# Gated linear attention two heads at a time, in pieces between the products of the second projection, whose columns come in another order

## The chip, the cores and the metric

The kernel runs on one core of one Trainium2 chip. Such a core has five engines that run side by side, each on its own list of instructions: TensorE (PE, matrix products), VectorE (DVE), ScalarE (ACT), GpSimd (POOL) and SyncE (SP, which here only issues transfers). They meet at semaphores. Products land in PSUM, eight banks of 128 partitions by 512 fp32 numbers; all else stands in SBUF. The metric is the device time of one execution in microseconds (us).

## What is computed

Two blocks of a small language model follow each other on x of shape (1, 1024, 1024). The first is a bidirectional gated delta rule with windowed attention; the change does not touch it. The second block normalises x, scales and shifts it by a vector computed from a condition c and the 1024 x 6144 matrix w_ada, projects it, runs gated linear attention beside dilated attention, and adds the output projection and a gated feed-forward layer. What the change touches is the projection and this function of it:

```python
def gla_group(q, k, v, log_a, r, norm_g):     # 4 heads, dk 64, dv 128, 16 chunks of 64 tokens
    def step(state, inp):
        qi, ki, vi, gi = inp
        b = jnp.cumsum(gi, axis=-2)
        b_last = b[..., -1, :]
        o_inter = jnp.einsum('bhck,bhkv->bhcv', qi * jnp.exp(b), state)
        diff = b[:, :, :, None, :] - b[:, :, None, :, :]
        decay = jnp.exp(jnp.where(causal[:, :, None], diff, -jnp.inf))
        scores = jnp.einsum('bhik,bhjk,bhijk->bhij', qi, ki, decay)
        o = o_inter + jnp.einsum('bhij,bhjv->bhiv', scores, vi)
        state = state * jnp.exp(b_last)[..., None] + jnp.einsum(
            'bhck,bhcv->bhkv', ki * jnp.exp(b_last[:, :, None, :] - b), vi)
        return state, o
```

The gate log_a is log-sigmoid(16 columns of the projection @ gla_w_gate + bias) / 16. The modulation is `silu(c) @ w_ada + b_ada`, six vectors of 1024.

## The kernel before

The program is a row of blocks with a barrier of all engines between them: project1, delta_and_window, mix_and_project2, linear_attention, dilated_attention, mix_and_hidden_layer. The change touches the third and the fourth.

**mix_and_project2.** After the first block's output projection come the 25 column blocks of the second projection, b = 0 to 24, each 128 columns: blocks 0 and 1 are q of the linear attention (two heads to a block), 2 and 3 k, 4 to 7 v, 8 to 11 the output gate, 12 the 16 columns of the decay gate, 13 to 24 q, k, v of the dilated attention. A block is 48 products of 128x512 (`multiply_block`): 8 slices k of the contraction, for each two halves of the tokens, for each high weights by high operand, high by low, low by high. Weights go through two slots, w_stage, w_hi and w_lo. For block b + 2:

- SP loads w_stage (`load_weights`, L222), once the slot's last contents are split;
- ACT makes w_hi (`split_hi`, L230), once block b is summed;
- DVE makes w_lo (`split_lo`, L238), and PE's block b + 2 waits for it (w_lo_ready).

This document calls ACT's and DVE's turn b of their loops **pass b**: it begins when PE has summed block b and runs while PE multiplies block b + 1. In pass b ACT splits the weights of block b + 2 and copies block b's sums out of PSUM (L1991 into conv_in for blocks 0 to 7 and 12; L1996 into y_tok, which POOL stores to memory, for the others). DVE splits and then does two steps of the modulation, `modulate` (L1534, L1537): a row block of w_ada times a number of c, added to ada_sum. There are 48 steps, 16 of them before block 0, so passes 0 to 15 have two each. w_ada has two buffers, too. SP's list is in one order, written out by hand: weights of block b, then two loads of w_ada, each of which waits until the step that last used its buffer is done, then weights of block b + 1, and so on. After blocks 5, 9, 13 and 17 PE sums ada_sum over partitions (`modulation_sums`, L1547), and the next row of steps (passes 4, 8, 12) waits for that sum.

**linear_attention** is a block of its own for all four heads (q_gla, k_gla, v_gla in conv_in). Gates are summed (L2087), turned into log_sum by ACT and a scan of DVE (L2226). The decay between two tokens of a chunk doesn't factor over the whole chunk; so scores are made at 7 levels. At level lv DVE takes distances (L2248), ACT the exponential (part, L2198), DVE scales queries (L2256), POOL keys (L2074) into pair_qk, PE multiplies 64x64 tiles (L2138) into lvb, and DVE's copy_predicated (L2263) picks those of this level into sc. Each level waits for the last. Keys and values are turned (L2104, L2095), states are updated (PE L2113, DVE L2277), outputs summed (L2159, L2165). Extra products (`keep_busy`, L259) stand before each group of scores.

Of the kernel before, what the change touches and what calls it, by code (L numbers as in the profile page):

```python
# [14 lines left out]
P = 128  # L15
# [122 lines left out]
def build(nc, t):  # L138

    ctx = ExitStack()  # L140
    with ctx:
# [1372 lines left out]
        w_sel = sb("w_sel", [SW_HEADS, 4, P], F32, stM)  # L1514
# [417 lines left out]
        acc_d, _, mix_sync, mix_pool, mix_pe, next_blocks, mix_act, mix_dve = out_projection(  # L1932
            0, "mix1", C1, lambda i: block_of(w_out_v, i), DN_ONW, True, (s_zl, 32), None, NORM1_G, MOD_SC1, MOD_SH1,
            lambda i: block_of(w_in2_v, i), w_sel, 1, 17, stM, "left")
# [4 lines left out]
        N_KEEP, GLR2 = 8, 12  # L1939
        C3 = C2 + 25  # L1940
        STAGED2 = [b for b in range(N_KEEP, 25) if b != GLR2]

        with nc.Block(name="mix_and_project2") as block:
            @block.sync
            def _(sp):
                mix_sync(sp)
                sp.wait_ge(acc_free, C2 + 2)
                sp.dma_start(resid_v, m_resid[:, :, :]).then_inc(s_x1, 16)
                for q in range(2 * KT, 2 * KT + 2):
                    load_ada(sp, q)  # L1950
                for b in range(2, 25):
                    first = b * P if b < GLR2 else GLR_AT if b == GLR2 else AQ_AT + (b - GLR2 - 1) * P
# [8 lines left out]
            @block.gpsimd  # L1961
            def _(pool):
                mix_pool(pool)
                for n, b in enumerate(STAGED2):
                    pool.wait_ge(acc_free, C2 + b + 3)
                    pool.dma_start(scratch2(n), stage[:, n % 4, :]).then_inc(s_stage_sp[n % 4], 16)
                for s in range(4):
                    pool.wait_ge(s_stage_sp[s], 16 * (STAGED0[s] + 4))

            @block.tensor  # L1970
            def _(pe):
                mix_pe(pe)
# [8 lines left out]
            def _(act):  # L1981
                mix_act(act)
                nc.scalar.preload_act_table(ACT.Silu)
                for b in range(25):
                    c = C2 + b
# [3 lines left out]
                    if b < N_KEEP or b == GLR2:  # L1989
                        dst = gates if b == GLR2 else conv_in[:, b, :]  # L1990
                        nc.scalar.activation(dst, src, ACT.Copy).then_inc(acc_free, 1)  # L1991
                        continue
                    n = STAGED2.index(b)
                    if n >= 4:
                        act.wait_ge(s_stage_sp[n % 4], 16 * (STAGED0[n % 4] + n // 4))
# [12 lines left out]
        stM.close()  # L2008

# [961 lines left out]
```

## Time and profile before

| | us |
|---|---|
| time, median of 3 runs | 2368.22 (2359.99 to 2374.12) |
| the profiled execution, its time | 2372.62 |
| its span | 2370.8 |
| PE busy | 2183.7 (92%) |
| DVE busy | 1160.9 (49%) |
| ACT busy | 727.6 (31%) |
| POOL busy | 373.8 (16%) |

In a row of the trace the first number is the start, the second the time from the group's first start to its last end, then engine, line, operation, output and inputs, shapes and count; in brackets the engine's idle time before it and what ended it. L numbers are lines of the kernel before; mix_tb, lvb and the like are banks of PSUM. Starts of dense matmuls lie closer than their durations, since they are pipelined.

### The profile page before, as it was taken

The numbers are of one execution on the slowest core, as the hardware profiler recorded it, in microseconds if no ns is written. First come the engines' busy times: TensorE is split into PE (matmuls) and PEld (weight loads), VectorE is DVE, ScalarE is ACT, GpSimd is POOL, SyncE is SP. The second block draws the span as 40 slices with busy tenths as digits, with TensorE's granted clock in tenths as the row PEclk, the third lists the DMA queues.
The fourth block names the chain that finished last, engine by engine and source line by source line (L and its number), as shares of the span: only waits on it lengthen the run. The fifth ranks groups of instructions, "written<-read, shape, count | busy, mean of one in ns | idle before, by whom it ended". The sixth has DMA issues, their size and how long they took to land. (4 is left out here: it accounts for less than half of the span.)

```text
span 2370.8 us, 33842 instructions
## 1 busy us (share of the span) xinstructions
PE 2183.7 (92%) x14414; PEld 1686.9 (71%) x14414; DVE 1160.9 (49%) x1699; ACT 727.6 (31%) x1265; POOL 373.8 (16%) x305
## 2 busy tenths in 40 slices
PE   7999978899897999999858788899999999999998
PEld 6888864677675778777635354677878878888887
DVE  5772336565755764232176466546443443443343
ACT  4113214233321342111131466445221221221221
POOL 3000013222323741000041221253000000000000
PEclk9999988897976999999968899899999999999999
DMA  5123330000003645454200400321111111111112
GB/s 201 46 65 95 89 129 1 2 2 2 2 2 119 212 129 171 131 162 135 92 10 2 192 1 1 115 80 55 53 41 49 54 34 56 52 38 54 47 38 93
DMA packets 186841, 168.98 MB, mean 71 GB/s; under 512 B 13544, under 2 KB 163900, under 8 KB 186564
## 3 DMA queue, kind: packets, MB, share of 16 engines
q1 hardware_dynamic: 180350, 146.25, 19.8%
q0 software_dynamic: 5360, 19.92, 2.1%
q8 instruction: 114, 1.87, 0.3%
q10 hardware_dynamic: 982, 0.65, 0.1%
q14 instruction: 35, 0.29, 0.0%
HBM read 138.49 MB, written 28.31 MB: 70 GB/s over the span
## 5 line engine op out<-in xcount | busy, mean ns | idle before, releaser
L250 PE MATMUL mix_acc<-mix_hi,w_hi 128*128 128x512 f32 x1040 | 410.1, 394 | 7.4 <-DVE w_lo L238 7.4
L252 PE MATMUL mix_acc<-mix_hi,w_lo 128*128 128x512 f32 x1040 | 408.7, 393 | 0.0
L251 PE MATMUL mix_acc<-m_lo,w_hi 128*128 128x512 f32 x1040 | 408.6, 393 | 0.0
L230 ACT ACTIVATE w_hi<-w_stage 128x1024 fp32r<-128x1024 f32 x154 | 162.6, 1056 | 552.5 <-PE mix_acc L252 197.9
L238 DVE TENSOR_TENSOR w_lo<-w_stage,w_hi 128x1024 fp32r<-128x1024 f32 x154 | 191.9, 1246 | 227.4 <-ACT w_hi L230 227.4
L2887 DVE SCALAR_TENSOR_TENSOR hidden<-mix_acc,hidden_conv,hidden 128x1023 f32<-128x1023 f32 x88 | 112.9, 1282 | 263.5 <-ACT hidden L2836 261.9
L250 PEld LDWEIGHTS mix_acc<-mix_hi,w_hi 128*128 128x128 f32 x1040 | 195.3, 188 | 55.3 <-DVE w_lo L238 11.2
L252 PEld LDWEIGHTS mix_acc<-mix_hi,w_lo 128*128 128x128 f32 x1040 | 195.3, 188 | 45.2
L251 PEld LDWEIGHTS mix_acc<-m_lo,w_hi 128*128 128x128 f32 x1040 | 195.3, 188 | 44.5
L250 PE MATMUL acc<-h_hi,w_hi 128*128 128x512 f32 x400 | 156.8, 392 | 0.9 <-issue 0.9
L252 PE MATMUL acc<-h_hi,w_lo 128*128 128x512 f32 x400 | 155.8, 390 | 0.0
L251 PE MATMUL acc<-h_lo,w_hi 128*128 128x512 f32 x400 | 155.6, 389 | 0.0
L1576 PE MATMUL mix_acc<-mix_hi,w_hi 128*128 128x512 f32 x320 | 129.8, 406 | 3.3 <-DVE m_lo L1869 2.0
L1578 PE MATMUL mix_acc<-mix_hi,w_lo 128*128 128x512 f32 x320 | 126.3, 395 | 0.0
L1577 PE MATMUL mix_acc<-m_lo,w_hi 128*128 128x512 f32 x320 | 126.3, 395 | 0.0
L2836 ACT ACTIVATE hidden<-mix_acc,hidden_conv 128x1024 f32<-128x1024 f32 x44 | 53.1, 1207 | 234.2 <-PE mix_acc L252 233.0
L774 DVE TENSOR_TENSOR raw<-acc,y_tok 128x1024 f32<-128x1024 f32 x27 | 33.1, 1225 | 134.0 <-PE acc L252 127.5
L2901 DVE SCALAR_TENSOR_TENSOR m_resid<-mix_acc,mod,m_resid 128x1024 f32<-128x1024 f32 x26 | 33.4, 1283 | 117.4 <-PE mix_acc L252 96.8
L250 PEld LDWEIGHTS acc<-h_hi,w_hi 128*128 128x128 f32 x400 | 75.1, 188 | 16.1 <-issue 0.9
L252 PEld LDWEIGHTS acc<-h_hi,w_lo 128*128 128x128 f32 x400 | 75.1, 188 | 15.9
L251 PEld LDWEIGHTS acc<-h_lo,w_hi 128*128 128x128 f32 x400 | 75.1, 188 | 15.4
L250 PE MATMUL mix_acc<-a_hi,w_hi 128*128 128x512 f32 x204 | 79.8, 391 | 3.5 <-DVE w_lo L238 3.5
(344 smaller groups left out, 3825.4 us busy)
## 6 DMA issues: line engine op xcount, KB each, us to landing
w_stage<-in_w_in SPq DMA_DIRECT2D x48, 512.0 KB, 5.4
w_ada<-in_w_ada SPq DMA_DIRECT2D x48, 512.0 KB, 4.8
w_stage<-in_w_up SPq DMA_DIRECT2D x44, 512.0 KB, 3.7
w_stage<-in_w_out SPq DMA_DIRECT2D x32, 512.0 KB, 4.2
spill<-y_tok POOLq DMA_DIRECT2D x24, 512.0 KB, 4.5
m_resid<-resid_spill SPq DMA_DIRECT2D x2, 4096.0 KB, 14.5
conv_in<-spill SPq DMA_DIRECT2D x3, 2048.0 KB, 12.3
w_stage<-in_w_down SPq DMA_DIRECT2D x16, 384.0 KB, 3.4
```

Source lines behind the costliest of these rows:

```text
L230: nc.scalar.activation(w_hi[:, slot], w_stage[:, slot], ACT.Copy).then_inc(w_hi_ready, 1)
L238: nc.vector.tensor_tensor(lo, w_stage[:, slot, 0:lo.shape[1]], hi.bitcast(F32), ALU.subtract).then_inc(w_lo_ready, 1)
L250: nc.tensor.matmul(acc[:, h, :], w_hi[:, slot, k, :], hi[:, k, tok], start=k == 0, stop=False)
L251: nc.tensor.matmul(acc[:, h, :], w_hi[:, slot, k, :], lo[:, k, tok], start=False, stop=False)
L252: mm = nc.tensor.matmul(acc[:, h, :], w_lo[:, slot, k, :], hi[:, k, tok], start=False, stop=k == kts - 1)
L774: nc.vector.tensor_tensor(raw[:, c % 2, 2:SEQ + 2], acc[c % 2][:, :, :].rearrange("p a b -> p (a b)"), rs[:, :], ALU.mult).then_inc(acc_fr ...
L1576: nc.tensor.matmul(dst, w_hi[:, slot, k, :], hi[:, k, tok], start=u == 0, stop=False)
L1577: nc.tensor.matmul(dst, w_hi[:, slot, k, :], lo[:, k, tok], start=False, stop=False)
L1578: mm = nc.tensor.matmul(dst, w_lo[:, slot, k, :], hi[:, k, tok], start=False, stop=u == KT - 1)
L2836: nc.scalar.activation(hidden[:, x, gv, :], acc_flat(l), ACT.Identity, bias=hidden_conv[:, 3, up:up + 1], scale=hidden_conv[:, 2, up:up + ...
L2887: nc.vector.scalar_tensor_tensor(dst[:, d:], src[:, :SEQ - d], hidden_conv[:, k, up:up + 1], dst[:, d:], ALU.mult, ALU.add).then_inc(s_tap ...
L2901: nc.vector.scalar_tensor_tensor(m_resid[:, j, :], acc_flat(l), mod[:, MOD_G2 + j:MOD_G2 + j + 1], m_resid[:, j, :], ALU.mult, ALU.add).th ...
```

## The change

The block linear_attention is gone. Its work is done inside mix_and_project2, for heads 0 and 1 (pair p = 0) and then for heads 2 and 3 (p = 1), with tiles of half the size. Its buffers are now laid into ones that are free by then (m_resid, m_tmp, conv_in, the three banks mix_tb).

- The columns come in the order PROJECT2: the output gate first, then the decay gate (b = 4), then q, k and v of pair 0 (b = 5 to 8) and of pair 1 (b = 9 to 12). Blocks 13 to 24 are as before. Blocks 0 to 3 and 13 to 24 are stored to memory.
- Each pair has a base, 8 and 15. Relative time r = b - base on PE; ACT, DVE and POOL do their part of r in pass b - 1, after their split and, on DVE, ahead of the two modulation steps. PE runs its pieces ahead of slice k of block b.
- r = -2: gates, log_sum; -1: k_end, distances of levels 0 and 1; 0, 1, 2: two levels each, turning of keys (1) and values (2); 3: level 6, states from here; 5 and 6: outputs.
- Three loads (gate weights, the scan's reset, the level masks) stand in SP's list ahead of the w_ada loads of block 2. keep_busy is gone from this part. Queries are scaled by 1/8 in ACT's copy of the columns, no more on DVE.

```diff
+        GLR2 = 12
+        PROJECT2 = (8, 9, 10, 11, GLR2, 0, 2, 4, 5, 1, 3, 6, 7, *range(GLR2 + 1, 25))
...
+        BASE = (8, 15)
+        PAIRS = range(2)
...
+                sp.dma_start(w_gate, t["gla_w_gate_2"][0]).then_inc(s_gin, 16)
+                sp.dma_start(reset_gla, t["c_dn"][:, 0:SEQ]).then_inc(s_gin, 16)
+                const_load(sp, "level", s_gin)
                 for q in range(2 * KT, 2 * KT + 2):
                     load_ada(sp, q)
                 for b in range(2, 25):
...
                     load_weights(sp, C2 + b, w_in2_v[:, :, first:first + P], (C2 + b) % 2)
                     for q in range(2 * KT + 2 * b - 2, 2 * KT + 2 * b):
                         if q < ADA_STEPS:
...
             @block.gpsimd
...
+                    if r == -1:
+                        pool.wait_ge(s_gx, 3 * p + 1)
+                        nc.gpsimd.tensor_tensor(k_end, k_end, k_gla[:, p, :], ALU.mult).then_inc(s_ke, 1)
+                        keys(p, 0)
+                    if r in (0, 1):
+                        keys(p, 2 * r + 1)
+                        keys(p, 2 * r + 2)
...
             @block.tensor
...
+                def turn_keys(p, j):
+
+                    pe.wait_ge(s_ke, p + 1)
+                    if p or j:
+                        pe.wait_ge(*((s_gvc, 6 * p + 1) if j else (s_goc, 4)))
...
+                def outputs(p, j):
+
+                    if j == 0:
+                        pe.wait_ge(s_qe, p + 1)
+                        pe.wait_ge(s_gst, N_UP * (p + 1))
+                    else:
+                        pe.wait_ge(s_goc, 4 * p + j)
...
+                def gla_piece(p, r, k):
+
+                    if (r, k) == (-2, 5):
+                        gates_sum(p)
+                    level_at = {(0, 2): 0, (0, 6): 1, (1, 2): 2, (1, 6): 3, (2, 2): 4, (2, 6): 5, (3, 1): 6}
+                    if (r, k) in level_at:
+                        scores(p, level_at[r, k])
+                    if r == 1 and k in (0, 4):
+                        turn_keys(p, k // 4)
+                    if r == 2 and k % 2:
+                        turn_values(p, k // 2)
+                    update_at = {(3, 4): 0, (3, 6): 1, (4, 0): 2, (4, 2): 3, (4, 4): 4, (4, 6): 5, (5, 0): 6, (5, 2): 7}
...
+                    out_at = {(5, 4): 0, (5, 6): 1, (6, 0): 2, (6, 2): 3}
...
-                    multiply_block(pe, c, c % 2, acc_d[c % 2], m_hi, m_lo)
+                    multiply_block(pe, c, c % 2, acc_d[c % 2], m_hi, m_lo, ready=ready)
...
             @block.scalar
...
+                    if r == 1:
+                        for j in range(2):
+                            copy_keys(p, j)
+                            level_exp(p, 4 + j)
+                    if r == 2:
+                        for j in range(4):
+                            copy_values(p, j)
...
+                    if r in (5, 6):
+                        for j in range(2):
+                            copy_out(p, 2 * (r - 5) + j)
...
             @block.vector
...
                 for b in range(25):
                     split_lo(dve, C2 + b + 2, (C2 + b) % 2)
                     if b % 4 == 3 and 2 <= b // 4 + 1 < N_MOD:
                         modulation_add(dve, b // 4 + 1)
+                    for p in PAIRS:
+                        gla_step(p, b + 1 - BASE[p])
                     for q in range(2 * KT + 2 * b, 2 * KT + 2 * b + 2):
                         if q < ADA_STEPS:
                             modulate(dve, q)
...
-        with nc.Block(name="linear_attention") as block:
...
-                        keep_busy(lvb[g][0][:, :, :, :].rearrange("p a b c -> p (a b c)"), 8 if lv == 0 else 4)
```

VectorE's list in passes 7 and 8 before; w_lo is the split, ada_sum the two modulation steps, mod the sum's bias:

```order
L238 TENSOR_TENSOR w_lo<-w_stage,w_hi 128x1024
L1555 TENSOR_TENSOR mod<-modb,b_ada 128x8
L1537 SCALAR_TENSOR_TENSOR ada_sum<-w_ada,cond,ada_sum 128x1024 x2
L238 TENSOR_TENSOR w_lo<-w_stage,w_hi 128x1024
L1534 TENSOR_SCALAR ada_sum<-w_ada,cond 128x1024
```

The same list from pass 8 on after the change (L2311 queries, L2303 distances, L2318 choosing; m_resid is where pair_qk, log_sum and sc now stand):

```order
L238 TENSOR_TENSOR w_lo<-w_stage,w_hi 128x1024
L2311 TENSOR_TENSOR m_resid<-conv_in 128x128x4
L2303 TENSOR_TENSOR conv_in<-m_resid 128x256x2 x2
L2318 COPY_PREDICATED m_resid<-const_level,mix_tb 128x512 x2
L2311 TENSOR_TENSOR m_resid<-conv_in 128x256x2
L2318 COPY_PREDICATED m_resid<-const_level,mix_tb 128x512 x2
L2303 TENSOR_TENSOR conv_in<-m_resid 128x512 x2
L1535 TENSOR_SCALAR ada_sum<-w_ada,cond 128x1024
```

Six steps of the attention, ten instructions with waits for ACT, POOL and PE among them, now stand between the split and the first modulation step.

TensorE's list at block 9 before, its first rows and its end:

```order
L250 MATMUL mix_acc<-mix_hi,w_hi 128x512 [waits acc_free,w_lo_ready]
L251 MATMUL mix_acc<-m_lo,w_hi 128x512
L252 MATMUL mix_acc<-mix_hi,w_lo 128x512
...
L1547 MATMUL modb<-const_base,ada_sum 128x1 [waits mod_ready,w_ada_used]
```

The same block after (L2100 turns keys, L2089 are the 32 score products of a level; the products between them are left out):

```order
L2100 MATMUL mix_tb<-const_base,m_resid 128x128 [waits k_end_ready,acc_free,w_lo_ready]
...
L2089 MATMUL mix_tb<-m_resid 64x64 [waits level_chosen,level_keys,level_queries]
L2089 MATMUL mix_tb<-m_resid 64x64 x31
L250 MATMUL mix_acc<-mix_hi,w_hi 128x512
...
L2100 MATMUL mix_tb<-const_base,m_resid 128x128 [waits gla_turned_copied,k_end_ready]
...
L2089 MATMUL mix_tb<-m_resid 64x64 [waits level_chosen,level_keys,level_queries]
...
L1548 MATMUL modb<-const_base,ada_sum 128x1 [waits mod_ready,w_ada_used]
```

Where PE had one wait at the start of the block and one behind it, there are now four more, the last two in its second half.

## Rows read from the trace of the kernel before

**Rows 1.** Windows: length, busy (count) of PE, PEld, DVE, ACT, POOL, PE clock, DMA

```profile
964.00:1098.00 134.00, 126.55 (x565) 102.37 (x563) 41.16 (x37) 22.50 (x23) 4.33 (x8) 1.00 0.52 161
1183.00:1307.80 124.80, 86.67 (x1268) 53.03 (x1268) 84.36 (x117) 32.41 (x36) 38.12 (x17) 0.75 0.03 8
```

**Rows 2.** Timeline of VectorE: passes 5, 6 and 15 of the projection

```profile
965.07 2.67 DVE L1537 SCALAR_TENSOR_TENSOR ada_sum<-w_ada,cond,ada_sum 128x1024 f32<-128x1024 f32 x2
975.29 1.23 DVE L238 TENSOR_TENSOR w_lo<-w_stage,w_hi 128x1024 fp32r<-128x1024 f32 x1 [7.55 <-ACT w_hi L230]
...
1085.45 1.23 DVE L238 TENSOR_TENSOR w_lo<-w_stage,w_hi 128x1024 fp32r<-128x1024 f32 x1 [7.80 <-ACT w_hi L230]
```

**Rows 3.** Timeline of SyncE and ScalarE between pass 5 and pass 6

```profile
968.13 0.43 SPq L222 DMA_DIRECT2D w_stage<-in_w_in  x1
...
974.19 1.06 ACT L230 ACTIVATE w_hi<-w_stage 128x1024 fp32r<-128x1024 f32 x1 [9.39 <-DMA w_stage<-in_w_in]
```

**Rows 4.** Waits of SyncE's queue, 903 to 1183 us: total, times, longest

```profile
SPq L1525 <- DVE ada_sum L1537: 122.6, 26, 10.5
```

**Rows 5.** Timeline of ScalarE and SyncE at both ends of linear_attention

```profile
1176.05 1.06 ACT L230 ACTIVATE w_hi<-w_stage 128x1024 fp32r<-128x1024 f32 x1 [8.90 <-PE mix_acc L252]
...
1183.03 0.34 SPq L2057 DMA_DIRECT2D w_gate<-in_gla_w_gate  x1
...
1307.85 0.80 SPq L2372 DMA_DIRECT2D qk_a<-spill  x2
```

**Rows 6.** Timeline of VectorE in linear_attention

```profile
1195.28 2.73 DVE L2212 TENSOR_SCALAR log_sum<-lvb,param 128x512 f32<-128x512 f32 x4 [16.92 <-PE lvb L2087]
1198.04 2.29 DVE L2217 SCALAR_TENSOR_TENSOR part<-log_sum 128x2048 f32<-128x2048 f32 x1
...
1206.58 4.47 DVE L2226 TENSOR_TENSOR_SCAN log_sum<-reset_gla,part 128x1024 f32<-128x1024 f32 x2
...
1213.37 4.62 DVE L2248 TENSOR_TENSOR part<-log_sum 128x1024 f32<-128x1024 f32 x4
...
1225.76 5.56 DVE L2256 TENSOR_TENSOR pair_qk<-conv_in,part 128x1024 f32<-128x1024 f32 x1
...
1237.10 2.66 DVE L2263 COPY_PREDICATED sc<-const_level,lvb 128x512 f32<-128x512 int32 x4
...
1255.63 2.94 DVE L2277 SCALAR_TENSOR_TENSOR conv_in<-conv_in,end_decay,ub 64x128 f32<-64x128 f32 x8
```

**Rows 7.** Timeline of GpSimd in linear_attention

```profile
1217.75 7.00 POOL L2074 TENSOR_TENSOR pair_qk<-conv_in,part 128x512 f32<-128x512 f32 x4 [4.30 <-ACT part L2198]
1224.72 5.52 POOL L2078 TENSOR_TENSOR k_end<-k_end,conv_in 128x2048 f32<-128x2048 f32 x1
```

**Rows 8.** Timeline of TensorE in linear_attention

```profile
1188.05 7.19 PE L2087 MATMUL lvb<-conv_in,w_gate 16*128 16x512 f32 x8 [12.10 <-DMA const_level<-in_c_level]
...
1239.55 1.16 PE L2138 MATMUL lvb<-pair_qk 64*64 64x64 f32 x64
...
1242.71 0.66 PE L2104 MATMUL ub<-const_base,k_end 128*128 128x128 f32 x4
...
1251.82 1.19 PE L2113 MATMUL ub<-v_gtok,k_end_tok 64*128 64x256 f32 x8
...
1294.67 1.08 PE L2159 MATMUL gob<-conv_in,q_exp 128*64 128x256 f32 x8
...
1296.71 1.08 PE L2159 MATMUL gob<-conv_in,q_exp 128*64 128x256 f32 x8
```

**Rows 9.** Windows of TensorE alone: length, busy (count), granted clock, DMA

```profile
1229.30:1232.70 3.40, 0.04 (x4) 0.97 0.02 5
1232.70:1235.80 3.10, 3.10 (x52) 0.50 0.00 0
1235.80:1242.70 6.90, 6.65 (x232) 0.99 0.01 2
1277.00:1293.80 16.80, 15.21 (x56) 0.50 0.00 0
```

More of the change, by code:

```diff
@@ L1938, in build @@
         s_stage_sp, STAGED0 = [*s_silu_sp, *s_raw_sp], (4, 4, 3, 3)
-        N_KEEP, GLR2 = 8, 12
+        N_KEEP = 8
         C3 = C2 + 25
-        STAGED2 = [b for b in range(N_KEEP, 25) if b != GLR2]
+        STAGED2 = [b for b, col in enumerate(PROJECT2) if col > N_KEEP - 1 and col != GLR2]
+        const_group("level", stM)
+        level = const("level").rearrange("p (l c) -> p l c", l=7)
+        end_decay = sb("end_decay", [P, 2, NCH], F32, stM)
+        q_gla, k_gla, v_gla = conv_in[:, 0:2, :], conv_in[:, 2:4, :], conv_in[:, 4:8, :]
@@ L1951, in _ @@
                 for b in range(2, 25):
-                    first = b * P if b < GLR2 else GLR_AT if b == GLR2 else AQ_AT + (b - GLR2 - 1) * P
+                    col = PROJECT2[b]
+                    first = col * P if col < GLR2 else GLR_AT if col == GLR2 else AQ_AT + (col - GLR2 - 1) * P
                     load_weights(sp, C2 + b, w_in2_v[:, :, first:first + P], (C2 + b) % 2)
@@ new lines, in scores @@
+                def scores(p, lv):
+                    if lv < 6:
+                        pe.wait_ge(s_pq, 6 * p + lv + 1)
+                        pe.wait_ge(s_pk, 6 * p + lv + 1)
+                    if lv:
+                        pe.wait_ge(s_pred, 2 * (NLV * p + lv))
+                    else:
+                        pe.wait_ge(s_gz, 4 * p + 2)
+                    kk, qq = (pair_qk[:, lv % 2], pair_qk[:, lv % 2]) if lv < 6 else (k_gla[:, p, :], q_gla[:, p, :])
+                    for n in range(NCH):
+                        tok = slice(n * CH, (n + 1) * CH)
+                        for par in range(2):
+                            r = rows_of(par)
+                            mm = nc.tensor.matmul(lvb[par][rows_of(n % 2), n // 2 * CH:(n // 2 + 1) * CH], kk[r, tok],
+                                                  qq[r, tok], start=True, stop=True)
+                    mm.then_inc(s_lv, 1)
@@ new lines, in gla_step @@
+                def gla_step(p, r):
+                    if r == -2:
+                        gate_front(p)
+                        log_sums(p)
+                    if r == -1:
+                        end_distance(p)
+                        distance(p, 0)
+                        distance(p, 1)
+                        queries(p, 0)
+                    if r == 0:
+                        queries(p, 1)
+                        distance(p, 2)
+                        if p == 0:
+                            dve.wait_ge(s_gzero, 3)
+                        choose(p, 0)
+                        queries(p, 2)
+                        choose(p, 1)
+                        distance(p, 3)
+                    if r == 1:
+                        queries(p, 3)
+                        distance(p, 4)
+                        choose(p, 2)
+                        queries(p, 4)
+                        choose(p, 3)
+                        distance(p, 5)
+                    if r == 2:
+                        queries(p, 5)
+                        choose(p, 4)
+                        choose(p, 5)
+                    if r == 3:
+                        choose(p, 6)
+                        for n in range(4):
+                            advance(p, n)
+                    if r == 4:
+                        for n in range(4, 12):
+                            if n == 8 and p == 0:
+                                dve.wait_ge(s_gzero, 4)
+                            advance(p, n)
+                    if r == 5:
+                        for n in range(12, N_UP):
+                            advance(p, n)
```

507 lines of the change are left out of this document (232 added, 275 removed).

## Prediction

> **What bounds the kernel now.** I read the windows first: the linear attention is a stage of 124.8 us in which PE is busy for 86.7 at a mean clock of 0.75, much of it keep_busy [rows 1]. Between its ends nothing else of the kernel runs [rows 5]. From 964 to 1098 us, in the second projection, PE is busy for 126.6 of 134 us [rows 1]: it looks like the bound, with 7 us of idle time. The timelines say otherwise. In pass 5 DVE's two modulation steps run from 965.07 for 2.67 us; SP then issues the next weights at 968.13; they land and ACT starts to split at 974.19, released by the DMA and not by PE; DVE splits at 975.29 [rows 2, 3]. SP's queue waited 122.6 us in total for the modulation steps [rows 4]. So passes 0 to 15 form a ring: modulation steps, load of w_stage, ACT's split, DVE's split, modulation steps. From 965.07 to the end of the split of pass 15 (1085.45 + 1.15) it turned ten times in 121.5 us [rows 2], 12.15 each; a block's 48 products take 10.88 (8.90 + the two operations behind it, 1.98) [rows 5]. Ring and PE are nearly matched, and whatever is put into the ring is paid in full.
>
> **What goes.** The stage from 1183.03 to 1307.85: 124.8 us [rows 5]. The 7 us from the last product (1176.0) to the stage's start, the last copy and store, stay and now stand ahead of the dilated attention.
>
> **What is added in the ring.** The change puts DVE's attention steps between split and modulation, in passes 5 to 14 all inside the ring (pass 15's modulation releases no weights). Prices for one pair are half of the old ones: distances 1.16 a level, choosing 1.3, a whole-row operation 1.15, scan 2.24, gate copies 1.37, a state step 0.74 [rows 6]; a query step half of 1.2, the whole-row price, 0.6; ACT 1.0 for 1,024 numbers [rows 3]; POOL 1.75 for keys, 2.76 for k_end [rows 7]; PE 1.1 for a level's scores, 0.5 for four transposes, 0.3 for a state update (four in 1.19), 1.8 for the gates (half of 7.19 is a pair at the clock of 0.5, half again at 1.0) [rows 8]. A slice k is 10.88 / 8 = 1.36. For two tiles of outputs of a pair, two starts 2.04 apart cover one tile of both pairs [rows 8], so 2.04 if the halves of the array work side by side as now; the new order puts a full-height product between them, and products one behind the other would give 3.6 (a gate product of 512 columns takes 0.9 at full clock, 7.19 / 4 / 2 [rows 8]; four of 256 columns and eight of 128 scale to 4 x 0.45 + 8 x 0.22). I take 2.7, nearer to the row that shows the same products.
>
> What counts is the time from the end of DVE's split (T) to the start of the modulation. PE is by then already parked in its block at the first piece that needs this pass, because that block's weights came a turn earlier:
>
> - Pass 5: gates 2.5, ACT's exp and ln 2.1, then 1.2 + 2.24: 8.1.
> - Pass 6: end distance, levels 0 and 1, queries: 4.3 if POOL doesn't disturb, 8.0 if it does (below).
> - Pass 7: queries, distance, choosing 3.2, then PE's level 1 (it waits for that choosing) 1.8, queries, choosing, distance: 7.9.
> - Pass 8: ACT copies keys at T + 0.4, PE turns four, runs slices 4 and 5, scores, slices 6 and 7, then the modulation sum for which step 32 waits: 10.6 beyond the usual.
> - Pass 9: ACT copies values at T + 0.4, PE turns, two slices, turns, a slice, level 5 at 8.3; choosing: 9.7.
> - Pass 10: choosing, update 1, two slices, updates 2 and 3, two state steps: 8.0.
> - Pass 11: three groups of updates with two slices between: 11.2.
> - Pass 12: last state at 1.4, slices, outputs 0, a slice, the gates of pair 1, a slice, outputs 1 at 15.4; ACT's copy of them stands ahead of pair 1's exp and ln in its list, so log_sum is done at 21.7: 21.2 beyond the usual.
> - Pass 13: outputs 3 wait for ACT's copy of this pass (0.4), end at 4.9; then as pass 6: 12.9.
> - Pass 14: as pass 7: 7.9.
>
> Sum 105.5, less the 1.2 us that steps 32 and 40 already waited in the ring of before: **+104.3**.
>
> **What is added behind the ring.** From T of pass 15, PE is the bound. It is parked in block 16 at its second turn and ends that block at T + 9.3. Blocks 17 to 21 take 10.88 each and their pieces: 5.9 (2 levels, 4 turns, the modulation sum), 2.6, 3.3, 6.8, 5.4, together 78.5. Three bare blocks: 32.6. That is 120.4 from T to the last product, against 1176.0 - 1086.6 = 89.4 before [rows 2, 5]: **+31.0**.
>
> Balance: 104.3 + 31.0 - 124.8 = +10.5 us. On the profiled execution (2372.62, 4.4 above the median) it makes 2383; on the median, 2379.
>
> **Two terms in that sum are inferred.** The clock: after an idle stretch of 3.4 us PE ran 3.1 us at 0.5 (1.2 GHz), then at 0.99 (2.4 GHz) [rows 9]. In passes 7 to 15 PE is parked 4 to 8 us each time, so I let the first 3.1 us behind each wait run at half speed: 12 us of the sum. Bounds: 0, and the fourth row of [rows 9], where 16.8 us at 0.50 followed such a gap although PE was busy for 15.2 of them (rival 3).
>
> POOL: a query step of DVE took 5.56 us instead of 1.2 while POOL's k_end product ran beside it, and ended about when that did; the copies to states beside another POOL operation took no longer (2.94 for eight) [rows 6, 7]. Both the distances of level 1 and the queries of passes 6 and 13 now meet POOL's k_end and keys; I make them wait: 9 us in all with 0.8 each in passes 7 and 14. Bounds 0 and 9.
>
> The Trainium skill, SBUF — State Buffer, section "SBUF: two separate sides", gives the rule: the pair of ports is an exclusive lock between a two-input DVE operation and a GpSimd operation that reads SBUF, held for the whole instruction. By that rule the modulation step, two inputs in SBUF, would be shut out too where POOL still makes keys, up to 1.75 us in a pass; without the lock the sum would be 9 us lower. The trace's 5.56 agrees with it.
>
> What I cost at nothing: the three loads ahead of w_ada in SP's list (three issues like the 0.43 of [rows 3], so 0 to 1.3; they stand before pass 0, and no row of the ring shows them); ACT's exp table, now loaded after block 3, where ACT waits 9.4 for weights [rows 3]; POOL's stores from block 13 on, which stand ahead of its keys and wait for ACT's copy, done when DVE's split is; DVE's and ACT's steps of passes 16 to 20, at most 9 us beside a block of 10.88 and its pieces. Were the cover there gone, DVE's 2 or 3 us beyond it would be late in each of five blocks.
>
> **Rivals.**
>
> 1. *The ring isn't in series with the attention.* SP would get its weights early enough and only PE's pieces count: scores 15.4, gates 3.6, turns 6, updates 9, outputs 22: 56; less up to 7 us of idle time [rows 1] that they fill. The gain is 124.8 - 54 = 71: 2297. For it: PE's 126.6 of 134 busy. Against: rows 3 and 4, and the order of DVE's list, where the modulation comes last. Chance 0.10.
> 2. *Ring in series, but neither the half clock nor the port counts.* 10.5 - 12 - 9 = -10.5: 2358. For it: PE's pieces are short and much of them may run while DVE is late anyway. Against: rows 9 and the 5.56. Chance 0.25.
> 3. *The clock stays down.* With PE parked 4 to 8 us in each turn of 20 to 30, the granted clock stays at 0.5 through the rest of the block, as in the fourth row of [rows 9]. Then each slice behind the wait costs 1.36 us more, beyond what is counted: three in passes 8, 11, 12 and in block 16, two in 9, one in 10, 15 in all or 20 us, and some 6 for scores, outputs and gates: 2379 + 26 = 2405. It decides if the low stretch behind a wait is over 6 us. Chance 0.18.
>
> The forecast itself, ring in series with both terms: 0.47, from 2364 (the port or half of the clock absent, outputs at 2.04, which takes off 7 x 0.66 us) to 2394 (outputs at 3.6, 7 x 0.9 us more, and 0.2 us at each of some 40 changes between small and large products, which no row prices).
>
> **The numbers.** A measurement of this kernel tells 0.5%, 12 us, from no change: below 2356 is faster, above 2380 slower. Forecast: half below 2380, half above (0.24, 0.23). Rival 1 is faster. Rival 2 splits, 0.12 faster, 0.13 the same. Rival 3 is slower. Faster 0.22, same 0.37, slower 0.41. The forecast stands at the border. The range leaves out rival 1 and the outer parts of 2 and 3: 2346 to 2410.
>
> **What would show it.** DVE's distance between splits, now 12.15, would be near 20 behind passes 5 to 7, 23 behind 8, 33 behind 12, 25 behind 13, and back to 13 to 18 from pass 17 on, with ACT's w_hi released by the DMA up to pass 15 and by PE after. From the split of pass 5 to that of pass 15: 226 instead of 121.5. PE should wait for DVE and ACT in blocks 8 to 16, 4 to 8 us each, and run at 0.5 for about 3 us behind each. The last product lies 135 us later than 1176. If the first of these distances stays near 12, rival 1 holds and the sum is wrong at its root; if they are 2 us shorter each, rival 2.

## The result and the profile after

The changed kernel takes 2400.6 us (median of four, 2394.8 to 2411.0) against 2364.1 (four runs, 2347.0 to 2374.1): a ratio of 1.0157, with an interval of 1.0119 to 1.0194. That is slower by 1.6%, some 36 us, where 2379 was forecast and 2346 to 2410 was the range. The sign of the sum was right, its size was not: +10.5 had been worked out.

The profiled execution took 2394.76 us, its span 2392.9 (before 2372.62 and 2370.8). The first lines of its page, busy time by engine:

```profile
PE 2183.7 (91%) x14318; PEld 1685.4 (70%) x14346; DVE 1164.2 (49%) x1718; ACT 729.7 (30%) x1272; POOL 371.1 (16%) x308
```

Nothing in them tells where the time went; the busy times are nearly those of before. The timeline of the sync engine, at the start of the mix and projection stage and at the first load of the dilated attention:

```profile
753.31 0.30 SPq L1628 DMA_DIRECT2D w_small<-in_c_heads  x1
...
1332.10 0.81 SPq L2462 DMA_DIRECT2D qk_a<-spill  x2
```

The attention starts 24.3 us later than before (1307.85 [rows 5]). In this execution everything ahead of the stage, which the change doesn't touch, had ended some 7 us earlier than in that of before (753.31 against 760.12 at the same load). So from there to the start of the attention it is some 31 us longer. Such differences between executions are why only distances inside the stage are compared below.

VectorE's, ScalarE's and the sync engine's rows of passes 5 and 6 (all engines' timeline; start, duration, in brackets idle time and what ended it):

```profile
954.44 1.23 DVE L238 TENSOR_TENSOR w_lo<-w_stage,w_hi 128x1024 fp32r<-128x1024 f32 x1 [7.02 <-ACT w_hi L230]
...
961.73 2.29 DVE L2281 TENSOR_TENSOR_SCAN m_resid<-conv_in 128x1024 f32<-128x1024 f32 x1
963.94 2.65 DVE L1538 SCALAR_TENSOR_TENSOR ada_sum<-w_ada,cond,ada_sum 128x1024 f32<-128x1024 f32 x2
...
967.00 0.43 SPq L222 DMA_DIRECT2D w_stage<-in_w_in  x1
...
973.22 1.06 ACT L230 ACTIVATE w_hi<-w_stage 128x1024 fp32r<-128x1024 f32 x1 [12.78 <-DMA w_stage<-in_w_in]
974.31 1.23 DVE L238 TENSOR_TENSOR w_lo<-w_stage,w_hi 128x1024 fp32r<-128x1024 f32 x1 [7.71 <-ACT w_hi L230]
...
976.59 4.67 DVE L2303 TENSOR_TENSOR conv_in<-m_resid 128x512 f32<-128x512 f32 x4
981.18 1.75 DVE L2311 TENSOR_TENSOR m_resid<-conv_in 128x512 f32<-128x512 f32 x1
982.85 3.68 DVE L1538 SCALAR_TENSOR_TENSOR ada_sum<-w_ada,cond,ada_sum 128x1024 f32<-128x1024 f32 x2
...
993.76 1.23 DVE L238 TENSOR_TENSOR w_lo<-w_stage,w_hi 128x1024 fp32r<-128x1024 f32 x1 [7.22 <-ACT w_hi L230]
```

This is the ring of [rows 2, 3] with the attention inside it. Split at 954.44, the attention's steps, the two modulation steps at 963.94, the weights' issue at 967.00, their landing, ACT's split at 973.22 (released by the DMA), the next split at 974.31: 19.87 us instead of 12.15. From the split of pass 5 to that of pass 15 (1193.52) it is 239.1 us; before 121.5. In the ten passes between, the time from the end of DVE's split to the modulation adds up to 120.0 us, before to 1.5: 118.5 more, for 117.6 more from pass 5 to pass 15. The attention's steps were paid one for one.

The waits of the queue and of ScalarE, 900 to 1320 us (total, times, longest):

```profile
SPq L1526 <- DVE ada_sum L1538: 200.3, 25, 25.4
```

```profile
ACT w_hi L230 <- DMA w_stage<-in_w_in: 171.1, 15, 22.6
ACT w_hi L230 <- PE mix_acc L252: 54.7, 7, 12.9
```

The first was 122.6 [rows 4]. TensorE's own waits in the same window:

```profile
PE mix_tb L2089 <- DVE m_resid L2318: 10.9, 2, 6.8
PE mix_tb L2100 <- ACT m_resid L2187: 8.9, 2, 5.2
PE mix_tb L2120 <- DVE m_tmp L2332: 7.7, 1, 7.7
PE mix_tb L2120 <- DVE conv_in L2332: 7.6, 1, 7.6
...
PE mix_tb L2109 <- ACT m_resid L2193: 6.2, 1, 6.2
PE mix_tb L2135 <- ACT conv_in L2201: 5.1, 1, 5.1
```

They sit at the pieces: L2089 scores, L2100 turning keys, L2109 turning values, L2120 state updates, L2135 outputs. Windows of the stretch from the end of pass 5's split to that of pass 15's, and from there to the last product (columns as in [rows 1]):

```profile
955.60:1194.70 239.10, 179.90 (x1297) 131.20 (x1295) 100.14 (x123) 43.62 (x50) 25.77 (x16) 0.85 0.24 73
1194.70:1325.10 130.40, 129.98 (x824) 96.29 (x824) 36.27 (x60) 24.10 (x29) 12.29 (x13) 0.99 0.22 69
```

In the first PE is idle for 59.2 us and its mean clock is 0.85; in the second it is never idle. No engine is busy in the first for more than 75%: it is the ring that sets its time.

### The profile page after: what moved, and what is told of

Read it like the earlier page. It is cut to its first block and busy times, and to the rows that moved or that the text cites. A ratio compares the mean times of both kernels' runs of the same rounds, so it can differ in the third digit from the quotient of the medians.

```text
span 2392.9 us, 33732 instructions
## 1 busy us (share of the span) xinstructions
PE 2183.7 (91%) x14318; PEld 1685.4 (70%) x14346; DVE 1164.2 (49%) x1718; ACT 729.7 (30%) x1272; POOL 371.1 (16%) x308
## 5 line engine op out<-in xcount | busy, mean ns | idle before, releaser
L250 PE MATMUL mix_acc<-mix_hi,w_hi 128*128 128x512 f32 x1040 | 422.6, 406 | 6.4 <-DVE w_lo L238 6.4
L251 PE MATMUL mix_acc<-m_lo,w_hi 128*128 128x512 f32 x1040 | 415.8, 400 | 0.0
L252 PE MATMUL mix_acc<-mix_hi,w_lo 128*128 128x512 f32 x1040 | 415.0, 399 | 0.0
L1577 PE MATMUL mix_acc<-mix_hi,w_hi 128*128 128x512 f32 x320 | 129.2, 404 | 3.6 <-DVE m_lo L1870 2.0
L1579 PE MATMUL mix_acc<-mix_hi,w_lo 128*128 128x512 f32 x320 | 125.8, 393 | 0.0
L1578 PE MATMUL mix_acc<-m_lo,w_hi 128*128 128x512 f32 x320 | 125.7, 393 | 0.0
L250 PEld LDWEIGHTS acc<-h_hi,w_hi 128*128 128x128 f32 x400 | 75.1, 188 | 16.3 <-issue 0.9
```

Of the source, the lines that this page charges most:

```text
L250: nc.tensor.matmul(acc[:, h, :], w_hi[:, slot, k, :], hi[:, k, tok], start=k == 0, stop=False)
L251: nc.tensor.matmul(acc[:, h, :], w_hi[:, slot, k, :], lo[:, k, tok], start=False, stop=False)
L252: mm = nc.tensor.matmul(acc[:, h, :], w_lo[:, slot, k, :], hi[:, k, tok], start=False, stop=k == kts - 1)
L1577: nc.tensor.matmul(dst, w_hi[:, slot, k, :], hi[:, k, tok], start=u == 0, stop=False)
L1578: nc.tensor.matmul(dst, w_hi[:, slot, k, :], lo[:, k, tok], start=False, stop=False)
L1579: mm = nc.tensor.matmul(dst, w_lo[:, slot, k, :], hi[:, k, tok], start=False, stop=u == KT - 1)
```

## The experiments

Each ratio is to the kernel before, on the same chip, with its 95% interval. Where a time is called that of one execution, only distances inside its trace are used. They have a scatter of their own: the legs from the modulation to the next split, which none of the edits of the changed kernel with the closed ring touches, add up over passes 5 to 14 to 119.1 us in the changed kernel and to 115.4 to 122.5 in its four relatives below (outputs' order, GpSimd, the two fills).

**Open the ring in the changed kernel.** SP issues the weights of block b ahead of the two w_ada loads that wait for the modulation steps; the modulation then trails by a pass. Nothing else moves.

```diff
-                for q in range(2 * KT, 2 * KT + 2):
-                    load_ada(sp, q)
                 for b in range(2, 25):
...
-                    for q in range(2 * KT + 2 * b - 2, 2 * KT + 2 * b):
+                    for q in range(2 * KT + 2 * b - 4, 2 * KT + 2 * b - 2):
```

> The changed kernel with the same edit of SyncE's list. Ring in series with the attention's steps: without it only PE's pieces remain (gates 3.6, scores 16, turns 6, updates 12, outputs 8 x 4.6 = 37, together 75 us) and 5 to 15 us of short waits; against the 124.8 us of the removed stage and 7 of idle time that makes 40 to 55 us less than before, about 2315, ratio 0.977 to 0.983. If the passes are long because DVE's and PE's steps wait for each other and not because of the load: the time of the changed kernel, 1.5% above before.

Measured: 2326.6 us, ratio 0.984 (0.979 to 0.989). Windows of its trace, from the split of pass 5 to that of pass 15, and PE's waits in the stage:

```profile
959.00:1122.80 163.80, 161.16 (x1259) 118.55 (x1261) 99.76 (x123) 43.71 (x50) 27.59 (x16) 0.98 0.34 104
```

```profile
PE mix_tb L2087 <- issue: 1.9, 1, 1.9
PE mix_tb L2087 <- DVE m_resid L2316: 0.8, 1, 0.8
```

The stretch fell from 239.1 to 163.8. Of the 75.3 us, 56.6 are PE's idle time (59.2 against 2.6) and 18.7 are busy time (179.9 against 161.2) for the same products, at a mean clock of 0.98 instead of 0.85. The whole kernel became 3.1% faster than the changed one, some 74 us. The expectation, a ratio of 0.977 to 0.983, was narrowly missed. DVE's work in the stretch is the same to 0.4 us, so it wasn't too slow for its place; it stood in series with the load.

**The same edit in the kernel before.** If the ring was already the bound there, this gains a little, and it says what of the gain belongs to the change.

> The kernel before with one change: SyncE's list loads the weights of block b + 1 ahead of the pair of w_ada loads that stood in front of them, so the load no longer waits for the modulation steps of the pass just ended. If the ring (modulation, load, split, split) holds the passes at 12.15 us, DVE's splits should follow each other at PE's pace (10.9 us, 12.5 where the modulation sum stands) from pass 5 on, and PE's 7.4 us of idle time between 964 and 1098 us should go: 7 us faster than before, ratio 0.997. If the ring was only an accompaniment of a busy PE: no change.

Measured: 2356.1 us, ratio 0.996 (0.993 to 0.999). ScalarE's wait for the weights is gone; PE releases it:

```profile
ACT w_hi L230 <- PE mix_acc L252: 212.2, 23, 10.8
```

The splits of passes 5 and 15 are 111.7 us apart instead of 121.5. So the ring cost 10 us before, and about 75 with the attention in it. A cut that is worth 10 in one kernel and 75 in the other is the clearest sign of where the change paid. Against this better form of before, the changed kernel with the ring open still gains 1.2% (0.984 against 0.996).

**Half of the cut by another hand.** SP's list stays as it was; on DVE the modulation steps run ahead of the attention's, except in passes 8 and 12, where a modulation sum needs the attention's place kept.

```diff
+                    for part_of_pass in ((0, 1) if b % 4 == 0 else (1, 0)):
```

(part 0 is the attention's steps, part 1 the modulation.)

> The changed kernel with SyncE's list as it is; instead VectorE does the two modulation steps ahead of the attention's steps, in every pass but 8 and 12 (there the modulation needs a sum that PE makes behind the block whose pieces wait for these very steps). Ring in series: eight passes of the ten fall back to some 12 to 16 us between splits, passes 8 and 12 keep 24 and 37; the stretch from the split of pass 5 to that of pass 15 falls from 239 us to about 165 to 180, the kernel to 2335 to 2350, ratio to before 0.986 to 0.993. If it is the amount of DVE work in a pass and not its place ahead of the modulation: 239 us and 2400 stay, since the work is the same.

Measured: 2343.9 us, ratio 0.992 (0.988 to 0.996). From its timeline, pass 5:

```profile
956.22 1.22 DVE L238 TENSOR_TENSOR w_lo<-w_stage,w_hi 128x1024 fp32r<-128x1024 f32 x1 [7.12 <-ACT w_hi L230]
957.36 2.67 DVE L1538 SCALAR_TENSOR_TENSOR ada_sum<-w_ada,cond,ada_sum 128x1024 f32<-128x1024 f32 x2
...
960.42 0.43 SPq L222 DMA_DIRECT2D w_stage<-in_w_in  x1
...
966.19 1.06 ACT L230 ACTIVATE w_hi<-w_stage 128x1024 fp32r<-128x1024 f32 x1 [1.40 <-DMA w_stage<-in_w_in]
```

The attention's operations are the same, but the issue no longer waits for them. The distances are 12.07, 11.56 and 14.41 us behind passes 5, 6 and 7, and 24.70 and 35.89 behind passes 8 and 12, which kept the old order (24.06 and 37.10 in the changed kernel). Pass 5 to 15: 177.6 instead of 239.1. The two passes that weren't edited are the comparison that the trace holds within itself.

**The outputs' order.** Of the terms that the trace of after showed too small, the outputs stood out (below). This edit puts, in each tile, the two products with the state first and then the score products with the halves of the array in turn, as the kernel before did.

```diff
-                            for hd in range(2):
+                        for hd in range(2):
+                            for half in range(2):
+                                n, r = 2 * tt + half, rows_of(half)
```

> The changed kernel with the old order inside the output pieces: for each tile both state products, then the score products alternating between the halves of the array. The piece took 4.6 us against my 2.7. If the order is the cause (a full-height product between half-height ones lets none run side by side), a piece falls to about 2.1 to 2.6 us and, with seven of eight of them on the path, the kernel is 14 to 18 us faster than the changed one, ratio to before 1.008. If the piece is long for another reason (small products between large ones cost by themselves): 4.6 us stay and nothing changes.

Measured: 2383.2 us, ratio 1.008 (1.005 to 1.011), 0.8% better than the changed kernel's 1.0157. One outputs piece in the changed kernel and one with the edit (starts of groups of PE's products):

```profile
1257.14 0.65 PE L2139 MATMUL mix_tb<-m_resid 64*64 64x128 f32 x4
1257.72 0.65 PE L2135 MATMUL mix_tb<-m_resid 128*64 128x256 f32 x2
...
1260.60 0.65 PE L2139 MATMUL mix_tb<-m_resid 64*64 64x128 f32 x4
```

```profile
1253.33 0.65 PE L2135 MATMUL mix_tb<-m_resid 128*64 128x256 f32 x2
1253.91 0.65 PE L2141 MATMUL mix_tb<-m_resid 64*64 64x128 f32 x8
1254.49 0.65 PE L2135 MATMUL mix_tb<-m_resid 128*64 128x256 f32 x4
1255.08 0.65 PE L2141 MATMUL mix_tb<-m_resid 64*64 64x128 f32 x8
```

The changed kernel starts a group each 0.58 us, eight in a piece: 4.6 us. With the edit there are four groups, of twice the records and again 0.58 apart: 2.3 us. A group that holds one half's products takes as long as one that holds both halves': here the halves run side by side only when like products of both stand next to each other. The edit leaves the number of products as it is. In the two traces the passes and blocks with outputs became 3.6 us (pass 12), 4.1 (pass 13), 4.0 and 4.6 (blocks 20 and 21) shorter, 16.3 together: seven pieces of 2.3 us. The eighth, ahead of a wait, lies off the chain. The 18 us of the whole kernel are known to some 12 to either side, so they don't tell seven pieces from eight.

**Both edits together.**

> The changed kernel with both edits, SyncE's order and the order in the outputs. If the two causes are independent, all eight output pieces count now: 17 to 20 us below the run with SyncE's edit alone, about 2297, ratio to before 0.970 to 0.975.

Measured: 2296.8 us, ratio 0.972 (0.968 to 0.977). This version beats both kernels, before by 2.8% and the changed one by 4.3%. The outputs' share is larger here (0.972 against 0.984) than in the pair above, 28 us against 18; with intervals of some 11 us to either side the two can be the same, and between the two traces with the ring open the stretch from the stage's start to the dilated attention's differs by 20.9.

**GpSimd's share.** Its keys and k_end products are cut to the first columns; most of the keys are thereby left out of the result. DVE's own operations stay. Of the edit, the part for k_end:

```diff
-                        nc.gpsimd.tensor_tensor(k_end, k_end, k_gla[:, p, :], ALU.mult).then_inc(s_ke, 1)
+                        nc.gpsimd.tensor_tensor(k_end[:, 0:8], k_end[:, 0:8], k_gla[:, p, 0:8], ALU.mult
+                                                ).then_inc(s_ke, 1)
```

> The changed kernel with GpSimd's products for keys and k_end cut to their first columns (that part of the keys is left out), so that GpSimd holds nothing for long beside VectorE. If the waits of VectorE beside GpSimd are what lengthens them: four distances of pass 6 take 2.4 us (4.67 now), its queries 0.7 (1.75), its modulation steps 2.65 (3.68), the splits behind passes 6, 7, 13 and 14 come 4.4, 1.0, 4 and 1 us earlier, 10 us in all. If these operations are slow by their strided shapes: no change.

Measured, in one execution: 2378.79 us; pass 5 to pass 15 222.1 us, 17 less where 10 were expected. Of the 17, 13.3 lie between split and modulation, where the attention is; the other 3.7 are within the scatter of the legs behind it. Its pass 6, for the rows from 976.59 on in the changed kernel's:

```profile
975.98 2.50 DVE L2304 TENSOR_TENSOR conv_in<-m_resid 128x512 f32<-128x512 f32 x4
978.40 0.68 DVE L2312 TENSOR_TENSOR m_resid<-conv_in 128x512 f32<-128x512 f32 x1
979.00 2.67 DVE L1538 SCALAR_TENSOR_TENSOR ada_sum<-w_ada,cond,ada_sum 128x1024 f32<-128x1024 f32 x2
```

4.67 became 2.50, 1.75 became 0.68, and 3.68 became 2.67. So GpSimd's products delay each of these three. The single instructions of the changed kernel show how: three of the four distances take 0.69 as always, and the delay is in the one that meets GpSimd's product.

```profile
977.85 2.86 POOL L2029 TENSOR_TENSOR m_resid<-m_resid,conv_in 128x1024 f32<-128x1024 f32 x1 [46.62 <-ACT m_resid L2214]
978.39 2.87 DVE L2303 TENSOR_TENSOR conv_in<-m_resid 128x512 f32<-128x512 f32 x1
...
982.85 2.30 DVE L1538 SCALAR_TENSOR_TENSOR ada_sum<-w_ada,cond,ada_sum 128x1024 f32<-128x1024 f32 x1
```

The distance ends at 981.26, 0.55 behind GpSimd's product (980.71); the modulation step, 1.28 when alone, ends at 985.15, 1.08 behind GpSimd's second keys product (984.07). Each waited until GpSimd's whole instruction was done, as the query step did before (1231.32 against 1230.24, [rows 6, 7]). The port term was right in pass 6 (3.2 us gained here, 3.7 worked out) but for the modulation. Pass 13 gained 7.0: besides the port, PE wasn't parked there any more, and the outputs behind the wait ran at full clock:

```profile
1136.97 0.65 PE L2136 MATMUL mix_tb<-conv_in,m_resid 128*64 128x256 f32 x2 [0.16 <-ACT conv_in L2202]
```

```profile
1137.00:1141.60 4.60, 4.60 (x25) 1.00 0.28 114
```

In part this was luck: in this execution PE had run at 0.50 just before, from 1125.6 to 1135.8, in a piece of outputs off the chain. In the changed kernel the low stretch fell on the outputs that stand in the chain.

**PE's clock.** Constant products into a free bank fill four of the nine places in which PE is parked (blocks 8, 12, 13 and 15, which are waited for in passes 7, 11, 12 and 14), so that the clock stays up behind them. The counts of products were set from the length of the waits.

```diff
+                    warm = {(0, 0, 6): (gb, 36), (0, 4, 2): (lvb[1], 30), (0, 5, 2): (lvb[1], 30), (1, 0, 6): (gb, 14)}
+                    if (p, r, k) in warm:
...
+                        keep_busy(warm[p, r, k][0][:, :], warm[p, r, k][1])
```

> The changed kernel with products of constants into a free bank of PSUM in four of the nine places where TensorE is parked (ahead of slice 6 of block 8, slice 2 of blocks 12 and 13, slice 6 of block 15). If the half clock behind a wait is what I priced: granted clock 1.0 behind these four waits, the piece of updates of block 12 falls from 2.03 us for four instructions to 1.1, and the splits behind passes 7, 11, 12 and 14 come 0.8, 1.5, 1.5 and 0.6 us earlier, 4 to 5 us. If the first microseconds behind a wait are slow for another reason (filling, weights): no change.

Measured, in one execution: 2403.7 us, pass 5 to 15 238.8 us: no gain in the whole. From split to modulation pass 12 took 24.43 us (26.28 in the changed kernel) and pass 14 8.16 (8.74), so two of the four fills did what was expected; passes 7 (7.99 against 7.84) and 11 (14.01 against 12.92) didn't, and the legs behind the modulation took 122.5 us against 119.1, which hides the rest. In block 8 the constant products ran past the wait, and in block 12 they ended 2.0 us ahead of the piece, behind which the clock was low (windows of PE alone: length, busy, count, granted clock, DMA share, GB/s):

```profile
1089.90:1091.90 2.00, 0.03 (x1) 1.00 0.00 0
1091.90:1095.00 3.10, 3.10 (x7) 0.51 0.00 0
```

In these two places the test hadn't made the condition that it was to test. With the counts corrected (30, 40, 36, 18):

> As the run before with constant products, with their counts fitted to the waits it showed (30, 40, 36 and 18 of some 0.22 us; it had 36, 30, 30 and 14, which overshot in block 8 and left TensorE idle for 2.0 us in block 12, behind which the clock stood at 0.51 again). If the half clock is the price: from the end of the split to the first modulation step, pass 7 takes 7.0 us (7.84 in the changed kernel), pass 11 takes 11.4 (12.92), pass 12 24.4 (26.28), pass 14 8.1 (8.74), together 4.9 us less. If the pieces behind a wait are slow for another reason, the four stay within 0.3 us.

Measured, in one execution: 2396.1 us, which by itself tells nothing beside the changed kernel's 2394.8 to 2411.0. From the end of DVE's split to the modulation, pass 7 took 7.03 us (7.84 in the changed kernel), pass 11 11.89 (12.92), pass 12 24.52 (26.28), pass 14 8.15 (8.74): 4.2 us less together, where 4.9 were expected. Without a fill these four agree from execution to execution: 7.82 to 7.84, 12.9 to 13.3, 26.3 to 26.6 (the outputs' order apart), and 8.7 to 9.0, but for pass 14 with GpSimd's products cut. Behind the wait for the last state update of pair 0, in pass 12, PE ran at 1.00 in this kernel, and at half in the changed one:

```profile
1112.70:1115.80 3.10, 3.10 (x14) 1.00 0.02 5
```

```profile
1109.97:1113.10 3.13, 3.13 (x7) 0.50 0.00 0
```

The clock alone thus costs 0.6 to 1.8 us behind a wait.

Pass 8 tells the same without an edit of its own. PE came back at half the clock for 5.7 us in the changed kernel, for 4.6 and 2.8 with the fills (second and first try), and not at all in the kernel with the other order of outputs, where the wait before was 2.9 us and not 5.2. From split to modulation the pass took 12.20, 11.80, 10.90 and 9.58 us: each microsecond at half the clock cost nearly half a microsecond.

**The column order alone in the kernel before.** The projection's blocks come in the new order and the linear attention stays a stage of its own.

```diff
+        PROJECT2 = (8, 9, 10, 11, GLR2, 0, 2, 4, 5, 1, 3, 6, 7, *range(GLR2 + 1, 25))
```

> The kernel before with the new order of the columns alone (linear attention in its own stage). Both theories: nothing depends on the order as long as the stage stands behind all blocks; the stores to memory move from blocks 8 to 11 to blocks 0 to 3. Ratio 1.000 within 0.003. A loss here would mean that part of the 1.5% comes from the stores beside the loads of weights.

Measured: 2361.8 us, ratio 0.999 (0.996 to 1.002). The order itself costs nothing, and what the change costs is in the attention's place.

## Why the prediction was wrong in size and right in mechanism

The measured time lies in the stated range, 2346 to 2410. The sum, +10.5 us, missed by 26.

**The bound of before, right.** The ring was opened by SP's order in both kernels and by DVE's in the changed one: 10 us in the kernel before, 75 and, by DVE's order, 57 in the changed one (1.0157 less 0.9917).

**The terms in the ring, mostly right.** The time from the end of DVE's split to the first modulation step, worked out and measured. In passes 8 and 12 the wait and work for the modulation's sum are part of it (gross figures, 11.1 and 21.7).

| pass | 5 | 6 | 7 | 8 | 9 | 10 | 11 | 12 | 13 | 14 | sum |
|---|---|---|---|---|---|---|---|---|---|---|---|
| worked out | 8.1 | 8.0 | 7.9 | 11.1 | 9.7 | 8.0 | 11.2 | 21.7 | 12.9 | 7.9 | 106.5 |
| measured | 8.35 | 7.39 | 7.84 | 12.2 | 10.5 | 9.49 | 12.92 | 26.28 | 16.25 | 8.74 | 120.0 |

In passes 5, 6 and 7, where little of PE's stood in it, it came out to 0.6 us. The predicted distance from pass 5's split to pass 15's was 226, measured 239.1. The misses beyond that all lie in passes in which PE's slices, updates or outputs are in the chain.

**The term that failed: the price of the outputs.** "I take 2.7, nearer to the row that shows the same products", with 3.6 as the upper bound from products one behind the other. It measured 4.6, outside both. Seven pieces lie in the chain or in the tail behind it: 7 x 1.9 = 13.3 us, of which 5.7 in passes 12 and 13, and 7.6 in blocks 20 and 21. The distances between the splits there were 21.74 and 20.60 us and, with the order of before, 17.77 and 16.04. Two things were wrong in it. The reference row [rows 8] shows an order in which the halves alternate. In the new one a product of the other kind stands between like products of the two halves; so the case "one behind the other" was the nearer one. And its price of 0.45 for 256 columns, scaled from a 512-column product, measured 0.58 a group, eight times in a piece. Whether the 0.13 comes from the columns or from the change between large and small products, no run tells apart; the groups of the old order are 0.58 apart as well.

**The clock, undersized.** The 3.1 us at 0.5 behind each wait came from one row and was too short in most places. In the changed kernel PE ran at 0.50, busy, for 5.2, 3.0, 5.7, 5.6, 4.9, 4.5, 3.9, 11.8 and 3.4 us behind its nine waits of over 4 us in passes 6 to 14. Pass 7 is the place that fits:

```profile
992.00:998.20 6.20, 0.00 (x0) 0.70 0.01 3
998.20:1001.30 3.10, 3.04 (x67) 0.50 0.02 5
1001.30:1010.90 9.60, 9.60 (x103) 1.00 0.50 153
```

Behind the wait of pass 13 it stayed there for 11.8 us with PE busy all the time (windows of PE in the changed kernel):

```profile
1146.50:1158.30 11.80, 11.80 (x32) 0.50 0.11 44
```

and in pass 8 for over 5:

```profile
1016.10:1021.50 5.40, 5.36 (x15) 0.50 0.00 0
```

Outputs at half the clock are dear, since they are long: the piece of pass 13 took 8.4 us and not 4.6. With GpSimd's products cut, pass 13 became 7.0 us shorter; take off 3.3 for the port (pass 6 gave 3.2), and 3.7 are the clock's and the wait's. Rival 3's own condition, a low stretch over 6 us, was met in one of nine places. The total by the clock, from the two busy times of the stretch, is 18.7 us (179.9 against 161.2) and somewhat more, since the kernel with the ring open had its own 6.8 us at 0.50; the sum had 12.

**The port, right but for the modulation.** The Trainium skill, SBUF — State Buffer, section "SBUF: two separate sides", has the lock also shut out the modulation step, whose inputs are both in SBUF. The trace agrees. The two steps took 3.68 us instead of 2.67 in pass 6 and 3.62 in pass 7, and lost that 1.0 when GpSimd's products were cut; in both passes the delayed step ended 1.08 us behind GpSimd's instruction. The prediction told of this case and left it out of its sum. In pass 13 the steps came after GpSimd's last product and took 2.66.

**Behind the ring, right but for the outputs.** 120.4 us were worked out from the split of pass 15 to the last product and 130.4 measured; 7.6 of the 10 are the outputs'. The whole from the split of pass 5 to the last product: 369.5 us, before 210.9, so 158.6 more where 135.3 was worked out. The 23.3 us too little are nearly the 26 by which the ratio missed: 13.3 of outputs, 2.0 of modulation beside GpSimd, and for the rest of 8 us the clock (at least 6.7 more than in the sum) with what PE's other pieces cost beyond their prices. These last two I can't fully tell apart.

**What I costed at nothing.** DVE's work behind pass 15 was hidden: PE isn't idle in the 130.4 us (129.98 busy). The column order costs nothing that can be measured. ACT still waits at 22 of its splits, 15 times for weights and 7 for PE (the two rows above), so a load of its exp table would be covered. The three loads were not tried apart. Their issues take 3.9 us of SP's list (875.7 to 879.6), where 0 to 1.3 was given; the split of pass 0 comes 19.2 us behind the last one instead of 18.6, and by pass 5 nothing of it is left (58.2 us from the split of pass 0 to that of pass 5, before 60.1). In passes 12 and 13 of the kernel with the ring open the attention takes 24.7 and 18.1 us from split to modulation with no wait on PE: the modulation is late there and nothing feels it.

**The rivals.** Rival 1 gave 2297 for attention out of series. It was false for this change and is what an open ring makes true: 2326.6 with the outputs as they are, and 2296.8 with the old order. That the second agrees to the microsecond is partly luck, since its sum left out the modulation's sums and what was left of the low clock, and had 2.7 for an outputs piece of 2.3. Rival 2 (neither clock nor port, 2358) is refuted by the windows at 0.5 and by the run with GpSimd's products cut. Rival 3 (2405) came nearest in time, half for the wrong reason: only one place stayed low for over 6 us, and the outputs made up the rest. The measured time is inside the wide range, which had room for part of rival 3, and outside the forecast's own, 2364 to 2394, which was built on two prices for the outputs of which neither held. That the range held is thus luck in part.

## What to carry to other kernels

Before work is put into an engine's list, follow what is released by the step that then stands behind it. If that is a load's buffer, and another load stands behind the first in the same queue, a microsecond ahead of the step can be paid in full, as here, although the engine and PE look half idle or nearly full. Either issue the loads in the order in which they're needed, or put the work behind the releasing step: both took back the loss here, and the first turned a change that lost 1.6% into one that gains 1.6%.

When small products fill only one half of the output's rows, keep like products of the two halves next to each other in the list, and price a piece by its groups that can't run side by side, not by a row whose order is another.

## What the runs showed of the hardware

- A group of products of one half of the output's rows took the same 0.58 us as the group with both halves, for products with the state (256 columns) and for score products (128 columns) alike: 4.6 us for a piece against 2.3.
- Behind nine waits of 4.1 to 7.7 us PE ran at half the clock, busy throughout, for 3.0 to 5.7 us in eight places and for 11.8 in one. I found no rule for which.
- The low clock also came without any wait. With the ring open PE wasn't idle from 1057.9 on, and in the third outputs piece of pair 0 the clock fell for 6.8 us:

```profile
1084.40:1091.20 6.80, 6.80 (x20) 0.50 0.91 290
```

  In the same piece it fell, for 10.2 us each, in the kernel with the modulation first (from 1093.5) and in that with GpSimd's products cut (from 1125.6). With the ring open and the old order of outputs it didn't. Whether the order of the outputs is the cause, no run settles.
- 2.0 us without products was enough for the next 3.1 us to run at 0.51, in the one place where a fill fell short; a wait of 2.9 us (1021.7 to 1024.5 in the kernel with the other order of outputs, pass 8) left the next 5.6 us at 1.00.
- A step of DVE with two inputs in SBUF that began while an instruction of GpSimd ran ended 0.55 us (512 columns, 0.69 alone) or 1.08 us (1,024, 1.28 alone) behind it. The other way round, GpSimd's keys product took 1.77 us instead of 1.28 when DVE's query step had begun first (998.01 against 998.03). In the sum of a group this looks like a mild stretching: 2.67 to 3.68 for two modulation steps, 2.50 to 4.67 for four distance steps.
